# Expert mixture of a two-layer backbone: second product in column strips, nine weight slots, loops over three experts

## The chip, the cores and the metric

One core of one Trainium2 chip runs the whole program in float32. The metric is the device time of one execution in microseconds (us), the median of the runs.

## The reference

Two token groups go through two layers: 128 prompt tokens and 512 sample tokens, width 1024. Each layer is a mixer (layer 0: RG-LRU beside differential attention; layer 1: gated DeltaNet beside grouped-query attention), followed by an expert-choice mixture, which is what the change is about:

```python
def expert_choice_ffn(h, router_w, w1, w3, w2):
    B, T, D = h.shape
    n = B * T
    cap = max(1, EC_CAPACITY_FACTOR * n // N_EXPERTS)
    xf = h.reshape(n, D)
    aff = jax.nn.softmax(jnp.dot(xf, router_w).astype(jnp.float32), axis=-1)
    gate, idx = lax.top_k(aff.T, cap)
    xe = xf[idx]
    hid = jax.nn.silu(jnp.einsum('ecd,edf->ecf', xe, w1)) * jnp.einsum('ecd,edf->ecf', xe, w3)
    ye = jnp.einsum('ecf,efd->ecd', hid, w2) * gate[..., None].astype(h.dtype)
    out = jnp.zeros_like(xf).at[idx.reshape(-1)].add(ye.reshape(-1, D).astype(xf.dtype))
    return out.reshape(B, T, D)
```

There are 16 experts with hidden width 512. Each picks 64 of the 512 sample tokens and 16 of the 128 prompt tokens, so 80 rows for both groups together. Its three weights are 2 MB each, 6 MB for one expert and 192 MB for the 32 experts of the two layers.

## The kernel before

Both groups are worked on together: activations lie transposed in `xT` and `hT`, 128 partitions by 8 blocks of 640 tokens. PSUM is used as four pairs of banks, `pairs`, taken in turn (`take`, `filled`, `release`, `emptied`, L168 to L188): pair `p` of the array named `PSUM` has a semaphore for full and one for free. Each engine's order is written out by hand, at the end of `build`.

**Route** (`route_pe` L1358, `route_act` L1450, `route_dve` L1475, `route_pool` L1507). TensorE computes the logits, then turns `hT` back into token rows, five tiles of 128 rows; ScalarE copies them (L359, called by L1457) to `hrow`, which holds all five. TensorE also turns the affinities (L1396). VectorE then selects the top 64 and 16 of each expert, eight at a time (L1495 to L1497). GpSimd waits for all five tiles and stores them to DRAM (`h_rows`) with one DMA (L1510). Gates and indices are turned once more (L1421, L1422) and copied (L1502, L1505). In layer 1 the residual rows go out the same way, through `xrow`, which is the same place.

**Experts** (`moe_pe` L1519, `moe_act_run` L1591, `moe_dve` L1617, `moe_pool` L1650). GpSimd gathers an expert's 80 rows (L1659) into one of two `xe`. TensorE turns them (L1544, 8 matmuls), ScalarE copies them (L1596) to `xeT`. The first products (L1561) go with 64 weight columns stationary and the 80 tokens moving, in two column strips of the array: 128 calls, which the trace records as 256 matmuls, since a float32 product is two passes. SiLU (L1600) and VectorE's multiplication (L1627) give `hid`. The second product (L1573) has the 80 tokens of `hid` stationary and 512 columns of `w2` moving, for two halves and four blocks of the hidden width: 8 calls, 16 records. Its result is scaled by the gates (layer 0: half on ScalarE L1607, half on VectorE L1636; layer 1: VectorE L1632) into one of two `ye`, and GpSimd scatters it with an accumulating DMA (layer 0 L1689; layer 1 L1681 and L1683), each one waiting until the one before has landed.

All engines but GpSimd run this as a loop over two experts; TensorE's and ScalarE's loops go seven times and experts 14 and 15 are written out behind them, so that no rows are turned for a seventeenth.

**Weights.** `ring` has three slots of 2 MB, the arena three more (slots 3 to 5). SyncE's queue (`load_stream` L1704) issues every weight in one order. The first expert's three go out right behind the second half of the output projection's weights (L1720); the second expert's three when the ring's slots have been read (`experts_stream` L1738); from then on a weight of expert i is loaded (`load_expert` L1725, the DMA is at L1737) when expert i-2 has used that slot. Also on this queue, behind the first projection weights, are the tables of the later stages (`setup_late_dma` L302), among them eight DMAs for `cst64` (L311), and `sdel` (L315), which only layer 1 uses.

Of the kernel before, what the change touches and what calls it, by code (L numbers as in the profile page):

```python
# [78 lines left out]
def build(nc, io, outs):  # L79
    with ExitStack() as ctx:  # L80
# [20 lines left out]
        cst64 = sb("cst64", [P, len(BLOCKS), CK])  # L101
        rope = sb("rope", [P, ST, HD])
# [5 lines left out]
        dk_c = sb("dk_c", [P, 512])  # L108
        dv_c = sb("dv_c", [P, 512])
        late256 = sb("late256", [P, 256])  # L110
        csil = sb("csil", [P, 256])[:, :].rearrange("p (k c) -> p k c", c=32)
        gk_c, gv_c = late256[:, 0:128], late256[:, 128:256]
        sdel = sb("sdel", [P, 8, P])
# [3 lines left out]
        AR = 23480  # L117
# [3 lines left out]
        C64 = {n: cst64[:, i, :] for i, n in enumerate(BLOCKS)}  # L121
# [14 lines left out]
        hflat = hT[:, :, :].rearrange("p k t -> p (k t)")  # L136
        rows = ar(0, NT, D)

# [100 lines left out]
        slot_of, slot_uses = {}, [0] * 6  # L239
        last_in_slot = {}  # L240
        loads = []
        for l in range(2):
# [6 lines left out]
            base = list(slot_uses)  # L249
            for s in range(6):  # L250
                slot_uses[s] += NE // 2
                slot_of["exp", l, s] = base[s]
# [3 lines left out]
        slots = [ring[:, s, :] for s in range(3)] + [ar(4096 * s, 4096) for s in range(3)]  # L256
        w_here = [S(f"w_here{s}") for s in range(6)]
# [44 lines left out]
        def setup_late_dma(act):  # L302
# [5 lines left out]
            for c, parts in ((0, ((0, 0, 1), (1, 2, 4), (3, 7, 19))),  # L308
                             (CK, ((0, 0, 1), (1, 3, 4), (2, 2, 3), (3, 13, 19), (9, 7, 13)))):
                for i, a, b in parts:  # L310
                    act.dma_start(cst64[c:c + CK, i:i + b - a, :],  # L311
                                  io["consts"][a:b, c:c + CK, c:c + CK].rearrange("n p m -> p n m")).then_inc(q, 16)
            act.dma_start(dk_c[:, :], io["cache_diff_k"][0, 0].rearrange("t h c d -> t (h c d)")).then_inc(q, 16)
            act.dma_start(dv_c[:, :], io["cache_diff_v"][0, 0].rearrange("t h d -> t (h d)")).then_inc(q, 16)
            act.dma_start(sdel[:, :, :], io["state_delta"][0, 0].rearrange("r h k v -> k (r h) v")).then_inc(q, 16)  # L315
# [15 lines left out]
        LATE_ALL = 16 * (19 + 8)  # L331
# [104 lines left out]
        def setup_pool(g):  # L436

            g.wait_ge(S("zeroed"), 1)
            filled(g, ("mod_rows", 3))
            for half, tiles in enumerate((slice(0, 2), slice(2, NT))):  # L440
                n = (2, NT - 2)[half]
                g.dma_start(DR["m"].rearrange("(t p) d -> p t d", p=P)[:, tiles, :],
                            zeros.unsqueeze(1).broadcast_to((P, n, D))).then_inc(S(f"y_room{half}"), 16)
# [8 lines left out]
        MOD_RAW = 21920  # L452
# [17 lines left out]
        def mod_turn_pe(pe, i, pair=None):  # L470
# [4 lines left out]
            for f in range(4):  # L475
                last = pe.transpose(ps[:, f * P:f * P + P], mrow[i % 2][:, f * P:f * P + P], ident)
            finish(last, u)

        def mod_act(act, i):
# [3 lines left out]
            release(copy(act, mrow[i % 2], filled(act, u)[:, 0:512]), u)  # L483
# [98 lines left out]
        sq = ar(20000, 2, T)  # L582
        ssum = ar(21280, T)
        rstd = ar(19300, T)
# [22 lines left out]
        diag5 = ar(20000, T)  # L607
# [267 lines left out]
        def layer0_act(act, step):  # L875
# [14 lines left out]
            act.wait_ge(S("y_room0"), 16)  # L890
            act.wait_ge(S("y_room1"), 16)
# [26 lines left out]
        def layer0_dve(v, step):  # L918
# [20 lines left out]
            v.wait_ge(S("y_room0"), 16)  # L939
            v.wait_ge(S("y_room1"), 16)  # L940
# [403 lines left out]
        lg = ar(18700, NT, NE)  # L1344
        logits4 = ar(18800, T)
        affT = logits4[0:NE, :]
        g16 = ar(19500, CAP)[0:NE, :]
        i16 = ar(19600, CAP)[0:NE, :].bitcast(U32)
        i16f = ar(19700, CAP)[0:NE, :]
        gateT = ar(19968, NE)[0:CAP, :]  # L1350
        idxT = ar(19984, NE)[0:CAP, :].bitcast(U32)
        idx_p = ar(19900, NE)[0:CAPP, :].bitcast(U32)
        hrow = ar(12800, NT, D)
        rows_m = ar(12800, NT, D)
        xrow = ar(12800, NT, D)

        grow = ar(17920, D)

        def route_pe(pe, l):
# [1606 lines left out]
```

## Time and profile before

| what | value |
|---|---|
| median of 3 runs | 1740.22 us (1737.58 to 1748.21) |
| the profiled execution | 1748.13 us, of which 1745.9 us are the span |
| TensorE busy | 1603.1 us, 92% of the span, mean granted clock 0.963 |
| ScalarE / VectorE / GpSimd busy | 430.3 / 627.4 / 248.5 us |
| the two expert stages | 504.8 to 779.3 us and 1457.9 to 1733.4 us |
| DMA bytes in all | 324.84 MB |

The profile is of one execution; durations below are its own. "Busy" of TensorE is when a matmul is in flight, not how full the array is. The chain of waits is the sequence of work that ended last. In the rows an arrow reads "output <- inputs", `x` is a count, brackets give the idle time before and what ended it, `PE` is TensorE, `PEld` its weight loads, `SPq` the queue of SyncE.

### The profile page before, as it was taken

What the parts mean: (1) busy time and instruction counts of PE and PEld (TensorE: products, weight loads), DVE (VectorE), ACT (ScalarE), POOL (GpSimd) and SP (SyncE); (2) the same over time, 40 slices, a digit from 0 to 9 for tenths busy, and PEclk for the clock granted to TensorE, in tenths of its full rate; (3) what the DMA queues carried; (4) which work ended last, traced back from release to release, by engine and by line L of the source; (5) the groups of instructions that cost most, each with busy time, mean ns of one, the idle gap of its engine ahead of it and who ended that gap; (6) DMA issues with size and microseconds to landing.
All of it is one profiled execution on the core that took longest, in us unless ns stands there. A gap on an engine that the chain in (4) does not pass through costs nothing.

```text
span 1745.9 us, 37958 instructions
## 1 busy us (share of the span) xinstructions
PE 1603.1 (92%) x16751; PEld 1036.2 (59%) x16751; DVE 627.4 (36%) x1279; ACT 430.3 (25%) x726; POOL 248.5 (14%) x251
## 2 busy tenths in 40 slices
PE   5999989999879999999999989888889958999997
PEld 2554435655447676766655468667675536676764
DVE  3543584641530000003049546644462171111110
ACT  3245414530401111103010245432231041100100
POOL 0000000000001111100000036155540001122211
PEclk9999999999979999997999999999999988999998
DMA  9635444031579999984121100011115126999995
GB/s 340 207 129 193 145 151 103 1 145 48 212 295 366 380 385 393 383 293 137 48 97 49 52 1 2 1 51 51 51 51 205 49 109 232 373 375 387 381 386 189
DMA packets 89167, 324.84 MB, mean 186 GB/s; under 512 B 10836, under 2 KB 16584, under 8 KB 80872
## 3 DMA queue, kind: packets, MB, share of 16 engines
q1 hardware_dynamic: 75296, 284.67, 43.1%
q0 software_dynamic: 9456, 32.65, 6.9%
q10 hardware_dynamic: 4312, 6.03, 1.0%
q8 instruction: 80, 1.31, 0.3%
q14 instruction: 23, 0.19, 0.0%
HBM read 301.17 MB, written 22.16 MB: 185 GB/s over the span
## 4 chain that ended last, share of the span: by engine, by line
PE 69%; DVE 7%; DMA 4%; issue 3%; ACT 1%; POOL 0%; POOLq 0%; ACTq 0%; DVEq 0%; SPq 0%
PE pairs L223 19%; PE pairs L1561 14%; PE pairs L1573 11%; DMA ring<-in_exp_w 3%; PE pairs L1544 2%; PE pairs L1236 2%; PE pairs L345 1%; PE pairs L2063 1%; PE pairs L2043 1%; PE pairs L1250 1%; PE pairs L2270 1%; PE pairs L2026 1%; PE pairs L1781 1%; PE pairs L734 1%; PE pairs L2281 1%
## 5 line engine op out<-in xcount | busy, mean ns | idle before, releaser
L223 PE MATMUL pairs<-hT,ring 128*128 128x128 f32 (+1 forms) x1120 | 306.1, 435 | 2.2 <-ACT hT L359 2.2
L223 PEld LDWEIGHTS pairs<-hT,ring 128*128 128x128 f32 x1120 | 170.3, 192 | 138.5 <-issue 138.4
L359 ACT ACTIVATE arena<-pairs 128x512 f32<-128x512 f32 (+6 forms) x212 | 124.0, 603 | 392.2 <-PE pairs L223 126.5
L223 PE MATMUL pairs<-ring,hT 128*128 128x512 f32 (+1 forms) x448 | 178.4, 557 | 0.0
L1561 PEld LDWEIGHTS pairs<-arena 128*64 128x64 f32 x4096 | 145.9, 139 | 15.4 <-issue 15.3
L1561 PE MATMUL pairs<-arena 128*64 128x80 f32 x4096 | 149.1, 235 | 3.4 <-issue 2.4
L1561 PEld LDWEIGHTS pairs<-arena,ring 128*64 128x64 f32 x4096 | 142.9, 137 | 13.9 <-issue 13.9
L1561 PE MATMUL pairs<-arena,ring 128*64 128x80 f32 x4096 | 145.8, 233 | 0.8 <-issue 0.6
L223 PEld LDWEIGHTS pairs<-ring,hT 128*128 128x128 f32 x448 | 84.4, 190 | 90.1 <-issue 87.1
L1573 PE MATMUL pairs<-ring,arena 128*80 128x512 f32 x256 | 112.8, 593 | 1.1 <-DMA ring<-in_exp_w 1.1
L1627 DVE TENSOR_TENSOR arena<-hT,pairs 128x160 f32<-128x160 f32 x64 | 20.6, 321 | 259.1 <-PE pairs L1561 259.1
L1573 PE MATMUL pairs<-arena 128*80 128x512 f32 x256 | 112.6, 592 | 0.8 <-DMA arena<-in_exp_w 0.8
L1573 PEld LDWEIGHTS pairs<-ring,arena 128*80 128x80 f32 x256 | 37.6, 152 | 64.2 <-issue 64.0
L1573 PEld LDWEIGHTS pairs<-arena 128*80 128x80 f32 x256 | 37.7, 152 | 63.6 <-issue 63.6
L359 DVE COPY arena<-pairs 128x512 f32<-128x512 f32 (+7 forms) x37 | 25.2, 704 | 127.2 <-PE pairs L223 120.7
L1323 DVE SCALAR_TENSOR_TENSOR xT<-pairs,modt,xT 128x512 f32<-128x512 f32 x24 | 18.0, 750 | 141.5 <-PE pairs L223 124.6
L1600 ACT ACTIVATE hT<-pairs 128x320 f32<-128x320 f32 x32 | 14.0, 438 | 213.5 <-PE pairs L1561 213.5
L465 PE MATMUL pairs<-ring,csil 128*32 128x512 f32 x320 | 46.4, 706 | 21.5 <-DMA ring<-in_w_mod 12.9
L1632 DVE SCALAR_TENSOR_TENSOR hT<-pairs,arena 80x1024 f32<-80x1024 f32 x16 | 20.5, 1280 | 125.7 <-PE pairs L1573 125.7
L1596 ACT ACTIVATE arena<-pairs 128x640 f32<-128x640 f32 x32 | 22.5, 704 | 173.4 <-PE pairs L1544 173.4
L1659 POOL DMA_INDIRECT hT<-h_rows,arena x32 | 29.6, 926 | 235.2 <-PE pairs L1544 190.3
L345 PE MATMUL pairs<-cst 128*128 128x512 f32 x110 | 59.5, 686 | 3.7 <-ACT arena L359 2.1
(390 smaller groups left out, 2129.7 us busy)
## 6 DMA issues: line engine op xcount, KB each, us to landing
arena<-in_exp_w SPq DMA_DIRECT2D x48, 2048.0 KB, 19.2
ring<-in_exp_w SPq DMA_DIRECT2D x48, 2048.0 KB, 21.1
ring<-in_w_mod SPq DMA_DIRECT2D x24, 2048.0 KB, 8.1
ring<-in_w_in_ab SPq DMA_DIRECT2D x5, 2048.0 KB, 13.4
ring<-in_w_in_cd SPq DMA_DIRECT2D x5, 2048.0 KB, 7.8
ring<-in_w_out SPq DMA_DIRECT2D x4, 2048.0 KB, 10.9
h_rows<-arena POOLq DMA_DIRECT2D x2, 2560.0 KB, 10.1
arena<-moe_rows ACTq DMA_DIRECT2D x4, 640.0 KB, 6.5
```

The source lines that it names most:

```text
L223: last = pe.matmul(out, lhs(k), rhs(k), start=(k == 0), stop=(k == KD - 1))
L345: pe.matmul(ps[:, 0:512], ident, cst[:, 0:4, :].rearrange("p a b -> p (a b)"), start=True, stop=True)
L359: return eng.activation(dst, src, ACT.Copy) if eng is nc.scalar else eng.tensor_copy(dst, src)
L465: last = pe.matmul(ps[32 * q:32 * q + 32, 0:512], csil[:, k, :], w[:, k, :], start=(j == 0), stop=(j == 1))
L1236: pe.matmul(ps[:, 0:512], q, k[:, 0:512], start=True, stop=True)
L1544: last = pe.transpose(ps[:, o:o + CAP], xe[par][:, k::KD], ident[0:CAP, 0:CAP])
L1561: last = pe.matmul(lin_of(j, f)[c:c + 64, :], w[:, k, f * P + c:f * P + c + 64], rhs, start=(k == 0), stop=(k == KD - 1))
L1573: last = pe.matmul(PSUM[0:CAP, 3, 512 * half:512 * half + 512], hid[par][:, f, :], w2[:, f, 512 * half:512 * half + 512], start=(f == 0), ...
L1596: act.activation(xeT[par], ps, ACT.Copy).then_inc(pair_free[0], 1)
L1627: v.tensor_tensor(hid[par][:, f, :], slu[par][:, f, :], lin[1][:, h], ALU.mult)\
L1632: v.scalar_tensor_tensor(out=ye[par], in0=PSUM[0:CAP, 3, :], scalar=gateT[:, bass.ds(i, 1)], in1=grow[0:CAP], op0=ALU.mult, op1=ALU.mult). ...
L1659: g.indirect_dma_start(xe[e % 2], None, DR["h", l], off(e)).then_inc(S(f"gathered{e % 2}"), 16)
```

## The change

- **Second product in strips.** The 64 sample rows and the 16 prompt rows are multiplied apart. Sample: 64 columns of `hid` stationary, 512 columns of `w2` moving, the two halves in two column strips of 64 (8 calls). Prompt: 16 columns stationary, 256 moving, in four strips of 32 (16 calls). The outputs so lie on other partitions; the gates and, in layer 1, the residual gate rows (`gate_s`, `gate_p`, `grow_s`, `grow_p`) are laid out to match, by six small matmuls in place of one transposition, and pair 3 is filled and freed twice per expert. Layer 0: sample on ScalarE, two instructions, prompt on VectorE, four. Layer 1: all six on VectorE.
- **Nine slots in three sets.** The arena gives six slots. Five weights (expert 0, two of expert 1) go out with the output projection's, the sixth when the rows are stored, the ring's three as before, now for expert 2. A weight of expert i is loaded when expert i-3 has used the slot. Three `xe` and three `ye`; one `xeT`, one `hid`, one `slu`.
- **Loops over three experts**, five times, and expert 15 behind them. A body is 3 x (128 + 8 + 8 + 16) calls on TensorE where it was 2 x (128 + 8 + 8).
- **Rows through three buffers.** Each tile of rows is stored by a DMA of its own; the fourth copy waits until the first tile has landed, the fifth for the second, and the residual rows of layer 1 go on in turn. The gathers wait for the indices alone and for the stores.
- **Layer tables share homes.** `rope`, `dk_c`, `dv_c`, `cst64`, `sdel` and the route's small tensors move into the arena. `cst64`, `sdel` and again `rope` are loaded at the start of layer 1, behind the third projection weight on SyncE's queue; VectorE, TensorE and GpSimd wait for them.

The core of the diff:

```diff
-        AR = 23480
+        AR = 27264
...
+        dk_c, dv_c = ar(25216, 512), ar(25728, 512)
+        rope = ar(26240, ST, HD)
+        sdel = ar(23480, 8, P)
+        cst64 = ar(25216, len(BLOCKS), CK)
...
+        SETS = ((3, 4, 5), (6, 7, 8), (0, 1, 2))
+        IN_SET = (6, 5, 5)
+        slot_of, slot_uses = {}, [0] * 9
...
+        LATE_ALL = 16 * (10 + 8)
+
+
+        def layer1_consts_dma(sp):
+            q = S("consts_here")
+            sp.dma_start(rope, io["rope"].rearrange("(t p) n -> p t n", p=P)).then_inc(q, 16)
+            for c, parts in ((0, ((0, 0, 1), (1, 2, 4), (3, 7, 19))),
+                             (CK, ((0, 0, 1), (1, 3, 4), (2, 2, 3), (3, 13, 19), (9, 7, 13)))):
+                for i, a, b in parts:
+                    sp.dma_start(cst64[c:c + CK, i:i + b - a, :],
+                                 io["consts"][a:b, c:c + CK, c:c + CK].rearrange("n p m -> p n m")).then_inc(q, 16)
+            sp.dma_start(sdel, io["state_delta"][0, 0].rearrange("r h k v -> k (r h) v")).then_inc(q, 16)
+
+        def consts_here(eng):
...
+        row_of = lambda n: ar(20480 + D * (n % 3), D)
+        row_uses = [0] * 3
+        row_use = {}
+        for l in range(2):
+            for n in (range(5), range(7))[l]:
+                row_uses[n % 3] += 1
+                row_use[l, n] = row_uses[n % 3]
+
+        def row_landed(eng, l, n):
+            eng.wait_ge(S(f"row_stored{n % 3}"), 16 * row_use[l, n])
...
-            pe.transpose(ps[0:CAP, 0:16], g16, ident[0:NE, 0:NE])
-            last = pe.transpose(ps[0:CAP, 16:32], i16f, ident[0:NE, 0:NE])
+            pe.transpose(ps[0:CAP, 16:32], i16f, ident[0:NE, 0:NE])
             if l == 1:
 
-                last = pe.transpose(ps[0:CAPP, 32:48], i16f[:, CAPS:CAP], ident[0:NE, 0:NE])
+                pe.transpose(ps[0:CAPP, 32:48], i16f[:, CAPS:CAP], ident[0:NE, 0:NE])
+
+
+            for c in range(2):
+                pe.matmul(ps[CAPS * c:CAPS * c + CAPS, 0:16], g16[:, 0:CAPS], ident[0:NE, 0:NE], start=True, stop=True)
+            for q in range(4):
+                last = pe.matmul(ps[32 * q:32 * q + 32, 512:528], g96[:, CAPS:CAPS + 32], ident[0:NE, 0:NE],
+                                 start=True, stop=True)
             finish(last, u)
             if l == 1:
                 residual_rows((3, 4))
...
-                release(copy(act, hrow[:, t, :], filled(act, u)), u)
+                if t >= 3:
+                    row_landed(act, l, t - 3)
+                release(copy(act, row_of(t), filled(act, u)), u)
...
-                act.wait_ge(S("h_stored"), 32)
                 for t in range(NT):
                     u = ("xr", t)
-                    release(copy(act, xrow[:, t, :], filled(act, u)), u)
+                    row_landed(act, 1, 2 + t)
+                    release(copy(act, row_of(5 + t), filled(act, u)), u)
...
-        xe = [hflat[0:CAP, 1024 * i:1024 * i + 1024] for i in range(2)]
-        ye = [hflat[0:CAP, 2048 + 1024 * i:3072 + 1024 * i] for i in range(2)]
-        xeT = [ar(20000 + 640 * i, 2, 4 * CAP) for i in range(2)]
-        hid = [ar(21280 + 320 * i, FT, CAP) for i in range(2)]
-        slu = [hflat[:, 4096 + 320 * i:4416 + 320 * i].rearrange("p (f t) -> p f t", f=FT) for i in range(2)]
-
-
-        PER = (1, 1, 2, 1)
+                g.dma_start(DR["h", l][t * P:t * P + P, :], row_of(t)).then_inc(S(f"row_stored{t % 3}"), 16)
+            if l == 1:
+                for t in range(3):
+                    emptied(g, ("xr", t))
+                    g.dma_start(outs["y_sample"][0][t * P:t * P + P, :], row_of(5 + t))\
+                        .then_inc(S("out_room0") if t == 2 else S(f"row_stored{(5 + t) % 3}"), 16)
+
+
+        xe = [hflat[0:CAP, 1024 * i:1024 * i + 1024] for i in range(3)]
+        ye = [hflat[0:CAP, 3072:4096], hflat[0:CAP, 4096:5120], ar(25856, D)[0:CAP, :]]
+        xeT = ar(24576, 2, 4 * CAP)
+        hid = ar(25216, FT, CAP)
+        slu = ar(25536, FT, CAP)
+
+
+        PER = (1, 1, 2, 2)
...
-                for f0, f1 in ((0, 2), (2, FT)):
-                    pe.wait_ge(pair_free[2], i * 2 + (base[2] + f1 // 2))
-                    for half in range(2):
-                        for f in range(f0, f1):
-                            last = pe.matmul(PSUM[0:CAP, 3, 512 * half:512 * half + 512], hid[par][:, f, :],
-                                             w2[:, f, 512 * half:512 * half + 512], start=(f == 0), stop=(f == FT - 1))
+                for f in range(FT):
+                    if f % 2 == 0:
+                        pe.wait_ge(pair_free[2], i * 2 + (base[2] + f // 2 + 1))
+                    for h in range(2):
+                        last = pe.matmul(y_sample[h], hid[:, f, 0:CAPS], w2[:, f, 512 * h:512 * h + 512],
+                                         start=(f == 0), stop=(f == FT - 1))
+                last.then_inc(pair_full[3], 1)
...
+                for f in range(FT):
+                    for q in range(4):
+                        last = pe.matmul(y_prompt[q], hid[:, f, CAPS:CAP], w2[:, f, 256 * q:256 * q + 256],
+                                         start=(f == 0), stop=(f == FT - 1))
                 last.then_inc(pair_full[3], 1)
...
-            with pe.Fori(0, NE // 2 - 1) as i:
-                expert(i * 2, 0, i * 2 + 1)
-                expert(i * 2 + 1, 1, i * 2 + 2)
-            expert(NE - 2, 0, NE - 1)
-            expert(NE - 1, 1, None)
+            with pe.Fori(0, NE // 3) as r:
+                for p in range(3):
+                    expert(r, p)
+            expert(NE // 3, 0, True)
...
+                act.wait_ge(pair_full[3], i * 2 + (base[3] + 1))
+                act.wait_ge(S(f"y_room{p}"), r * 16 + 16)
+                for h in range(2):
+                    ins = act.activation(ye[p][0:CAPS, 512 * h:512 * h + 512], y_sample[h], ACT.Copy,
+                                         scale=gate_s[64 * h:64 * h + 64, bass.ds(i, 1)])
+                ins.then_inc(pair_free[3], 1)
...
+                    v.wait_ge(pair_full[3], i * 2 + (base[3] + 1))
+                    v.wait_ge(S(f"out_room{p}"), r * 32 + 16)
+                    for h in range(2):
+                        q = slice(64 * h, 64 * h + 64)
+                        ins = v.scalar_tensor_tensor(out=ye[p][0:CAPS, 512 * h:512 * h + 512], in0=y_sample[h],
+                                                     scalar=gate_s[q, bass.ds(i, 1)], in1=grow_s[q], op0=ALU.mult,
+                                                     op1=ALU.mult)
+                    ins.then_inc(pair_free[3], 1)
+                v.wait_ge(pair_full[3], i * 2 + (base[3] + 2))
+                if l == 0:
+                    v.wait_ge(S(f"y_room{p}"), r * 16 + 16)
+                for q in range(4):
+                    t = slice(32 * q, 32 * q + CAPP)
+                    out, g = ye[p][CAPS:CAP, 256 * q:256 * q + 256], gate_p[t, bass.ds(i, 1)]
+                    if l == 1:
+                        ins = v.scalar_tensor_tensor(out=out, in0=y_prompt[q], scalar=g, in1=grow_p[t], op0=ALU.mult,
+                                                     op1=ALU.mult)
+                    else:
+                        ins = v.tensor_scalar(out, y_prompt[q], g, None, ALU.mult)
+                ins.then_inc(pair_free[3], 1)
...
-                if e >= 2:
-                    g.wait_ge(pair_full[0], base[0] + e - 1)
-                g.indirect_dma_start(xe[e % 2], None, DR["h", l], off(e)).then_inc(S(f"gathered{e % 2}"), 16)
+                if e >= 3:
+                    g.wait_ge(pair_full[0], base[0] + e - 2)
+                g.indirect_dma_start(xe[e % 3], None, DR["h", l], off(e)).then_inc(S(f"gathered{e % 3}"), 16)
...
                         sp.wait_ge(S("caches"), (48, 96)[c[1]])
-                        for j in range(3):
-                            load_expert(sp, c[1], 0, 0, j, False)
+                        for p, j in ((0, 0), (0, 1), (0, 2), (1, 0), (1, 1)):
+                            load_expert(sp, c[1], 0, p, j, False)
...
+        def rows_stored(sp, l):
+            if l == 0:
+                for t in range(2, NT):
+                    row_landed(sp, 0, t)
+            else:
+                for p in range(3):
+                    sp.wait_ge(S(f"out_room{p}"), 16)
+            load_expert(sp, l, 0, 1, 2, False)
+
         def experts_stream(sp, l, prev):
-            load = lambda *a: load_expert(sp, l, *a)
+            if l == 0:
+                rows_stored(sp, l)
             for j in sorted(range(3), key=lambda j: chunks[l].index(prev[j])):
                 read_by_now(sp, prev[j])
-                load(1, 1, j, False)
-            with sp.Fori(1, NE // 2) as i:
-                for par in range(2):
+                load_expert(sp, l, 0, 2, j, False)
+            if l == 1:
+                rows_stored(sp, l)
+            with sp.Fori(1, NE // 3) as r:
+                for p in range(3):
                     for j in range(3):
-                        load(i * 2 + par, par, j, True)
+                        load_expert(sp, l, r, p, j, True)
+            for j in range(3):
+                load_expert(sp, l, NE // 3, 0, j, True)
```

## Rows read from the trace of the kernel before

**Rows 1.** The page's first line: the span.

```profile
span 1745.9 us, 37958 instructions
```

**Rows 2.** Chain of waits, layer 0's experts: start us, us, what.

```profile
552.58 6.87 PE pairs L1573 x16
559.45 9.00 PE pairs L1561 x256
...
585.37 1.05 PE pairs L1544 x8
```

**Rows 3.** Stretches of one expert: busy times, PEclk, DMA share, GB/s.

```profile
569.50:586.42 16.92, 16.92 (x282) 12.12 (x280) 1.39 (x3) 3.11 (x4) 2.33 (x2) 1.00 1.02 378
...
1673.00:1692.53 19.53, 17.68 (x283) 12.43 (x283) 1.93 (x3) 1.85 (x3) 3.65 (x3) 1.00 1.01 377
```

**Rows 4.** Layer 0's first load of expert 2, W1: issue and time to landing.

```profile
L1737 SPq DMA_DIRECT2D arena<-in_exp_w x1: 347/347/347, 512.5 to 512.5; - x1
...
DMA to landing us min/median/max: 8.7/8.7/8.7
```

**Rows 5.** Layer 0's last load, W2 of expert 15, the same.

```profile
L1737 SPq DMA_DIRECT2D ring<-in_exp_w x1: 384/384/384, 745.7 to 745.7; - x1
...
DMA to landing us min/median/max: 22.4/22.4/22.4
```

**Rows 6.** Layer 1's last load, W2 of expert 15, the same.

```profile
L1737 SPq DMA_DIRECT2D ring<-in_exp_w x1: 384/384/384, 1699.8 to 1699.8; - x1
...
DMA to landing us min/median/max: 23.6/23.6/23.6
```

**Rows 7.** Timeline of TensorE: 16 matmuls in four strips, and what follows.

```profile
81.83 1.92 PE L465 MATMUL pairs<-ring,csil 128*32 128x512 f32 x16
83.68 8.92 PE L223 MATMUL pairs<-hT,ring 128*128 128x512 f32 x32
```

**Rows 8.** The page's DMA queue of instructions: packets, MB, share.

```profile
q8 instruction: 80, 1.31, 0.3%
```

**Rows 9.** Stretch 1110 to 1327 us, code without a loop: TensorE's records.

```profile
1110.00:1327.00 217.00, 183.06 (x3855) 144.18 (x3850) 113.79 (x193) 72.76 (x137) 101.10 (x116) 0.98 0.13 43
```

**Rows 10.** DMA of the same stretch: the queue of instructions.

```profile
q8 instruction: 30, 0.49, 0.9%
```

**Rows 11.** All DMA queues from 560 to 700 us, inside layer 0's loop.

```profile
q1 hardware_dynamic: 6410, 48.65, 86.5%
q0 software_dynamic: 1568, 5.31, 15.3%
```

**Rows 12.** Timeline of TensorE: the loop's first turn, and the code behind it.

```profile
524.56 6.58 PE L1561 MATMUL pairs<-arena,ring 128*64 128x80 f32 x182
531.78 2.84 PE L1561 MATMUL pairs<-arena,ring 128*64 128x80 f32 x74 [0.64 <-issue]
...
751.56 3.81 PE L1561 MATMUL pairs<-arena 128*64 128x80 f32 x103 [0.54 <-issue]
```

**Rows 13.** Timeline of TensorE: work that follows an idle time of about 3 us.

```profile
24.41 1.93 PE L465 MATMUL pairs<-ring,csil 128*32 128x512 f32 x16 [3.51 <-DMA ring<-in_w_mod]
...
31.88 3.64 PE L465 MATMUL pairs<-ring,csil 128*32 128x512 f32 x16
...
44.20 2.05 PE L712 MATMUL pairs<-hT,ring 128*128 128x512 f32 x2 [3.33 <-ACT hT L661]
...
504.78 11.93 PE L1561 MATMUL pairs<-arena 128*64 128x80 f32 x256 [1.04 <-ACT arena L1596]
```

**Rows 14.** Timeline of layer 0's route: row copies 2 to 5, affinities turned.

```profile
466.51 3.77 ACT L359 ACTIVATE arena<-pairs 128x1024 f32<-128x1024 f32 x4
...
471.75 0.71 PE L1396 MATMUL pairs<-cst,arena 128*16 128x128 f32 x5
```

**Rows 15.** DMA issues: a store of one row tile's size, quiet queues, us to landing.

```profile
out_new_state_delta<-sdel POOLq DMA_DIRECT2D x1, 512.0 KB, 3.9
```

**Rows 16.** Timeline of SyncE's queue at the start.

```profile
36.94 10.63 SPq L311 DMA_DIRECT2D cst<-in_consts  x8
```

**Rows 17.** Timeline of VectorE: the last expert's scaling in layer 1.

```profile
1733.50 1.28 DVE L1632 SCALAR_TENSOR_TENSOR hT<-pairs,arena 80x1024 f32<-80x1024 f32 x1 [6.80 <-PE pairs L1573]
```

More of the change, by code:

```diff
@@ L248, in build @@
                 last_in_slot[s] = c
[L249 to L252, printed above, removed]
+            for p, three in enumerate(SETS):
+                for s in three:
+                    slot_of["exp", l, s] = slot_uses[s]
+                    slot_uses[s] += IN_SET[p]
             loads.append((("experts", l), None, dict(last_in_slot)))
@@ L255, in build @@
                 last_in_slot[s] = ("experts", l)
-        slots = [ring[:, s, :] for s in range(3)] + [ar(4096 * s, 4096) for s in range(3)]
-        w_here = [S(f"w_here{s}") for s in range(6)]
+        slots = [ring[:, s, :] for s in range(3)] + [ar(4096 * s, 4096) for s in range(6)]
+        w_here = [S(f"w_here{s}") for s in range(9)]
         def chunk_src(c):
@@ L439, in setup_pool @@
             filled(g, ("mod_rows", 3))
-            for half, tiles in enumerate((slice(0, 2), slice(2, NT))):
-                n = (2, NT - 2)[half]
+            for part, tiles in enumerate((slice(0, 2), slice(2, 4), slice(4, NT))):
+                n = (2, 2, 1)[part]
                 g.dma_start(DR["m"].rearrange("(t p) d -> p t d", p=P)[:, tiles, :],
-                            zeros.unsqueeze(1).broadcast_to((P, n, D))).then_inc(S(f"y_room{half}"), 16)
+                            zeros.unsqueeze(1).broadcast_to((P, n, D))).then_inc(S(f"y_room{part}"), 16)
         mrow = [ar(22360 + 512 * i, 512) for i in range(2)]
         modsum = sm[:, 616:624]
-        MOD_RAW = 21920
+        mrow += [ar(25856 + 512 * i, 512) for i in range(2)]
+        mrow_of = lambda i: mrow[i % 2 + (2 if i >= 14 else 0)]
+        MOD_RAW = 26944
         def mod_rows_pe(pe, i, pair=None):
@@ L482, in mod_act @@
             u = ("mod_rows", i)
[L483 removed]
+            release(copy(act, mrow_of(i), filled(act, u)[:, 0:512]), u)
         def late_mod_rows(pe, i, j):
@@ L889, in layer0_act @@
             lru_root_act(act, 2)
-            act.wait_ge(S("y_room0"), 16)
-            act.wait_ge(S("y_room1"), 16)
+            for part in range(3):
+                act.wait_ge(S(f"y_room{part}"), 16)
             read_R_one(act, 0, 2, qkv_of(2), 0)
@@ L938, in layer0_dve @@
             lru_scan_dve(v, step, 3)
-            v.wait_ge(S("y_room0"), 16)
-            v.wait_ge(S("y_room1"), 16)
+            for part in range(3):
+                v.wait_ge(S(f"y_room{part}"), 16)
             read_R_one(v, 0, 2, qkv_of(2), 1)
@@ L1447, in beside_first_act @@
                 u = ("grow", g)
-                r = (slice(0, CAPS), slice(CAPS, CAP))[g]
-                release(copy(act, grow[r], filled(act, u)[r]), u)
+                ps = filled(act, u)
+                n, w = ((2, 512), (4, 256))[g]
+                for q in range(n):
+                    r = slice(P // n * q, P // n * (q + 1))
+                    ins = copy(act, (grow_s, grow_p)[g][r], ps[r, w * q:w * q + w])
+                release(ins, u)
         def route_act(act, step, l):
@@ L1786, in outputs_sp @@
         def outputs_sp(sp, n_out):
-            for par in range(2):
-                sp.wait_ge(S(f"out_room{par}"), 16 + 32 * NE // 2)
+            for p in range(3):
+                sp.wait_ge(S(f"out_room{p}"), 16 + 32 * IN_SET[p])
             sp.wait_ge(S("caches"), 16 * n_out)
```

189 lines of the change are left out of this document (89 added, 100 removed).

## The prediction

> **What bounds the kernel now.** I read the page first: a span of 1745.9 us [rows 1], with TensorE busy in 92% of it, so the order of reading is the chain of waits, then stretches of one expert, then the weights' DMA. In the chain the experts are TensorE and nothing else: 9.00 us of first products, 1.05 of turned rows, 6.87 of second product, together 16.92 us [rows 2]. A stretch of one expert shows TensorE busy in 16.92 of 16.92 us at the full clock, and the DMA share at 1.02 with it [rows 3]. So two limits lie close together. The reader should see how close: the first of layer 0's 42 loads inside the stage lands at 512.5 + 8.7 = 521.2 [rows 4], the last at 745.7 + 22.4 = 768.1 [rows 5]. That is 246.9 / 41 = 6.0 us for a weight and 18.1 for an expert, longer than TensorE's 16.92. The loads fall behind by 1.1 us per expert and are in time only because they begin ahead. In layer 1 the lead runs out: the last four stretches are 4.0 us longer in all than 4 x 16.92, the worst 19.53 [rows 3], and about 3.5 of it is waiting for weights.
>
> **Strips.** A record of the second product takes 6.87 / 16 = 0.429 us for 512 columns [rows 2]. The first products have 80 columns, alone 0.429 x 80 / 512 = 67 ns, and take 9.00 / 256 = 35 ns: two strips run beside each other at 1.9 times the speed. The sample part has 16 records of 512 columns in two strips: 16 x 0.429 / 1.9 = 3.6 us. The prompt part has 32 records of 256 columns in four strips. Sixteen such records of 512 columns take 83.68 - 81.83 = 1.85 us [rows 7], 0.116 each, so 32 at half the length are 1.85 us. Sum 5.45 instead of 6.87: 1.42 less for an expert, 45.4 for 32. Bounds: perfect overlap 5.15 (55 less); no overlap of the prompt's strips 3.6 + 32 x 0.215 = 10.5 (116 more). I take 5.45, since both rows are of the same forms of instruction.
>
> **Loads.** One more expert is at hand when the stage begins, so the stream is three loads or 18.1 us shorter. Layer 0's last load lands at 750.0. TensorE wants it at about 772.2 - 15 x 1.42 = 750.9: no wait. In layer 1 it lands at 1699.8 + 23.6 - 18.1 = 1705.3 [rows 6]; TensorE, freed of its 3.5 us of waits, wants it at 1726.3 - 21.3 - 3.5 = 1701.5, so 3.8 us may come back, if nothing else slows TensorE. The sixth arena load goes into a gap ahead of the stage and is wanted a whole expert later; bounds 0 and 6.0. One `xeT`, `hid` and `slu` cost nothing: each is written again only after TensorE's next product, and the copy to `xeT` has the second product of 5.45 us as its cover. Without that cover it would be 0.7 us per expert.
>
> **Loop bodies.** This is the term that I can't read off directly. Instructions are fetched in pieces: 80 packets, 1.31 MB [rows 8], 16 KB each. In code without a loop 3855 matmuls and 3850 weight loads [rows 9] take 30 packets [rows 10]: 257 records each. A record is an instruction, a packet 256 of them. The old body is 2 x 280 x 2 = 1120 and some waits: it touches five packets. From 560 to 700 us, four turns of the loop, the answer has no instruction queue at all [rows 11]: five packets and the one ahead stay. The new body is 3 x (256 + 8 + 16 + 32) x 2 = 1872, with its waits about 1900: 7.4 packets, so it touches eight or nine, and the one ahead makes nine or ten. If that is more than is kept, the loop's head is gone at each of the 4 jumps back in a layer, 8 in all.
>
> What a jump would cost: in straight code through the first products a packet lasts 256 / (512 / 9.0) = 4.5 us, and TensorE still runs dry for 0.64 and 0.54 us [rows 12]. So a fetch takes about 5.1 to 5.2 us while the weights stream. At a jump nothing has been asked for ahead; TensorE works off what it was given. That is between nothing and the whole second product of 5.45, so the stall is between 0 and 5.2; I take 3.5, the queue holding about the prompt part. Then the clock: of four idle times of 2.7 to 3.5 us, three were followed by half clock. 16 records took 3.64 us in place of 1.93, two took 2.05, and layer 0's first products, behind 2.7 us of idle and a short burst, took 11.93 in place of 9.0; after 3.51 us of idle it held [rows 13]. So 3/4 of 2.9 = 2.2 us. A jump costs 5.7, eight cost 45.6. Bounds for the whole: 0 (all kept) and 8 x (5.2 + 2.9) = 65 plus refetching.
>
> Which value? The trace bounds what is kept from below by six packets; that nine are kept no row shows. A store in powers of two that holds six and not nine is eight, and eight is just too small for body and look-ahead. I take the miss.
>
> [...]
>
> **Rows.** In layer 0 tile 0 is copied at 465.4 and its store lands no sooner than 3.9 us later [rows 15], at 469.3. Four copies run from 466.51 to 470.3 [rows 14]: the fourth tile waits 0.9, the fifth until tile 1 has landed (467.5 + 3.9 = 471.4) and ends at 472.3. The turned affinities at 471.75 need that pair, so 0.6 us later on the path through the selection; bounds 0 and 6, if stores land in 10. In layer 1 they take another pair: 0. The gates' six small matmuls for one add 0.3, indices copied ahead of gates give 0.2 back. Sum for all: +1.0.
>
> **Scaling.** Behind the last product VectorE has four narrow instructions for one of 1.28 us [rows 17]: between -0.3 and +0.5, taken as 0; the sample part is done beside the prompt product. If it were not hidden inside the loop, pair 3 would be late by under 3 us of the 10 it has.
>
> **Tables.** SyncE issues eight fewer DMAs, 10.63 us [rows 16], at the start, and some 16 us more at layer 1's. TensorE waits for neither stream: at the start it has the first projection, in layer 1 that of over 170 us. Cost 0; if that cover were gone, up to 16.
>
> **Sum.** Strips -45.4, layer 1's waits -3.5, rows and gates +1.0: -47.9. Eight jumps +45.6. Together -2.3; the loads' limit is then not reached. The profiled execution of 1748.1 (2.2 outside its span) would be 1745.8. The median stands 7.9 below it, so 1740.2 - 2.3 = 1738.
>
> **Rivals.**
> 1. The body stays: no jump costs. -47.9 + 3.8 from the loads' limit = -44: 1696. For it: nothing in the loop of before ever missed. Against: it was smaller by 750 instructions.
> 2. Slower: the miss also pushes out what follows. Place: layers' loops, every packet of every turn is fetched again, so each expert's first products run dry once more, 3 x 0.6 = 1.8 us a turn, 14.4 in eight. 1738 + 14.4 = 1752. It decides if the fetched head takes the place of the next packet. For it: a queue that is refilled in order would do so. Against: in the old loop kept packets were found and not fetched again.
> 3. The prompt's four strips run two by two: 3.7 for 1.85 us, +59 on any case. With the body staying 1755, with the miss 1797. Against: rows 7.
>
> **How the numbers follow.** Forecast 0.38, rival 1 0.32, rival 2 0.20, rival 3 0.10. The forecast's own range is 1720 to 1752 (clock held at all jumps: -17.6; stalls of 5.2 us: +13.6). About 1%, 17 us, is what a measurement tells from no change. Faster by more: rival 1 and the forecast's lower tail (0.08), 0.40. Slower by more: rival 3 and a quarter of rival 2, with half of that tail, 0.16. The rest 0.44. The range must hold rival 1 and most of rival 2: 1688 to 1762.
>
> **What would show it.** The second product: 3.6 and 1.85 us by their lines. Instruction packets inside 560 to 700: none for rival 1, one or two per turn for the forecast, seven or eight for rival 2. Every third expert's first products behind an idle time of some 3 us and at half clock; the stage's stretches 15.5, 15.5, 21 us. Landing times that shrink, not grow. Wrong would be: gaps at other experts, a wait for rows in the selection above 2 us, or a start of layer 1 that waits for tables.

## The result and the profile after

The changed kernel takes 1815.41 us (median of 4, 1813.46 to 1815.72), the kernel before 1744.22 beside it (4 runs, 1737.58 to 1749.46). The ratio is 1.0407, 95% interval 1.0374 to 1.0439: slower by 4.1%. The forecast was 1738, the range 1688 to 1762, and "slower" had 0.16. The range missed.

The page of the changed kernel: the span [rows 1], the queue of instructions [rows 8], and the first products by line (form, count, busy, mean ns, idle before).

```profile
span 1813.6 us, 40314 instructions
...
q8 instruction: 158, 2.59, 0.6%
...
L1611 PE MATMUL pairs<-arena 128*64 128x80 f32 x5632 | 228.5, 247 | 77.0 <-issue 76.0
...
L1611 PE MATMUL pairs<-arena,ring 128*64 128x80 f32 x2560 | 93.2, 233 | 8.3 <-issue 8.2
```

The packets are 158 where they were 80, and TensorE waits 84.2 us for "issue", for nothing that the profile shows, ahead of first products. Before it was 3.0 us. The chain of waits, layer 0, from the end of the loop's first turn on [rows 2]:

```profile
556.87 5.07 issue
561.93 4.34 PE pairs L1611 x72
566.28 0.87 issue
567.15 4.64 PE pairs L1611 x127
571.79 2.14 issue
573.93 2.17 PE pairs L1611 x57
576.10 1.04 PE pairs L1594 x8
577.14 3.58 PE pairs L1623 x16
580.72 1.85 PE pairs L1628 x32
582.58 9.00 PE pairs L1611 x256
...
605.45 1.51 issue
```

The sample part takes 3.58 us and the prompt part 1.85, as forecast. But TensorE stands still for 5.07 us behind the jump back, and again where a packet of instructions ends: 72 matmuls with their weight loads are 144 instructions, the 127 behind them 254, one packet of 256. The good and the bad stretch, as [rows 3]:

```profile
582.51:597.99 15.48, 15.48 (x316) 12.12 (x312) 2.57 (x6) 2.51 (x4) 2.33 (x2) 1.00 0.94 309
561.93:620.80 58.87, 48.93 (x937) 37.55 (x937) 7.71 (x18) 8.81 (x13) 7.01 (x7) 0.96 0.99 356
```

The middle expert runs at 15.48 us in place of 16.92. A whole turn of three, with the jump, takes 58.87 where three at that pace would be 46.4. The DMA queues in 560 to 700 us, where [rows 11] has no instruction queue:

```profile
q1 hardware_dynamic: 5754, 44.73, 83.8%
q0 software_dynamic: 1344, 4.59, 13.3%
q8 instruction: 21, 0.34, 1.0%
```

21 packets in 140 us are nine for each turn of 59.5: the whole body is fetched again every time. Layer 1, the second turn's start (TensorE's timeline), has it worse, since its body begins elsewhere in a packet: 19 matmuls, and the next packet is missing already.

```profile
1544.71 1.36 PE L1611 MATMUL pairs<-arena 128*64 128x80 f32 x19 [4.97 <-issue]
1550.25 10.82 PE L1611 MATMUL pairs<-arena 128*64 128x80 f32 x237 [4.18 <-issue]
```

The stages, from TensorE's timelines (first L1561 or L1611 to the end of the last second product):

| kernel | layer 0 | between | layer 1 | behind | span |
|---|---|---|---|---|---|
| before | 274.5 | 678.6 | 275.5 | 12.6 | 1745.9 |
| changed | 302.4 | 681.8 | 310.4 | 14.2 | 1813.6 |

Of the 67.7 us, 62.7 are in the two expert stages.

### The profile page after: what moved, and what is told of

Same layout as the page of the kernel before. It is cut to its first block, busy times and chain, and to the rows that moved or that the text cites. A ratio compares the mean times of both kernels' runs of the same rounds, so it can differ in the third digit from the quotient of the medians.

```text
span 1813.6 us, 40314 instructions
## 1 busy us (share of the span) xinstructions
PE 1588.8 (88%) x17797; PEld 1051.5 (58%) x17797; DVE 680.9 (38%) x1411; ACT 437.5 (24%) x742; POOL 253.6 (14%) x263
## 4 chain that ended last, share of the span: by engine, by line
PE 69%; DVE 7%; issue 7%; ACT 1%; DMA 1%; POOL 0%; POOLq 0%; ACTq 0%; DVEq 0%
PE pairs L225 18%; PE pairs L1611 17%; PE pairs L1623 6%; PE pairs L1628 3%; PE pairs L1594 2%; PE pairs L1251 2%; PE pairs L358 1%; PE pairs L2154 1%; PE pairs L2134 1%; PE pairs L1265 1%; PE pairs L2360 1%; PE pairs L2117 1%; PE pairs L2371 1%; PE pairs L749 1%; DVE arena L1535 1%
## 5 line engine op out<-in xcount | busy, mean ns | idle before, releaser
L1611 PE MATMUL pairs<-arena 128*64 128x80 f32 x5632 | 228.5, 247 | 77.0 <-issue 76.0
L1611 PEld LDWEIGHTS pairs<-arena 128*64 128x64 f32 x5632 | 221.5, 149 | 89.7 <-issue 89.6
L1685 DVE TENSOR_TENSOR arena<-arena,pairs 128x160 f32<-128x160 f32 x64 | 20.6, 321 | 350.1 <-PE pairs L1611 350.1
L1611 PE MATMUL pairs<-arena,ring 128*64 128x80 f32 x2560 | 93.2, 233 | 8.3 <-issue 8.2
L1611 PEld LDWEIGHTS pairs<-arena,ring 128*64 128x64 f32 x2560 | 90.4, 137 | 13.8 <-issue 13.8
L1623 PE MATMUL pairs<-arena 128*64 128x512 f32 x352 | 83.1, 599 | 0.5 <-issue 0.3
L480 PE MATMUL pairs<-ring,csil 128*32 128x512 f32 x320 | 46.4, 705 | 17.4 <-DMA ring<-in_w_mod 8.8
L663 ACT ACTIVATE arena<-xT 128x640 f32<-128x640 f32 x32 | 23.4, 736 | 155.6 <-DVE xT L1341 136.3
L2083 POOL TENSOR_TENSOR arena<-arena,sm 128x640 f32<-128x640 f32 (+1 forms) x40 | 43.1, 1081 | 89.2 <-DVE sm L2050 89.2
L2786 POOL TENSOR_TENSOR arena<-ring,arena 128x256 f32<-128x256 f32 x60 | 44.0, 749 | 82.4 <-DVE ring L2681 51.3
L1656 ACT ACTIVATE arena<-pairs 128x320 f32<-128x320 f32 x32 | 14.0, 438 | 159.0 <-PE pairs L1611 158.9
L1623 PEld LDWEIGHTS pairs<-arena 128*64 128x64 f32 x352 | 25.8, 136 | 40.1 <-issue 36.5
```

Of the source, the lines that this page charges most:

```text
L480: last = pe.matmul(ps[32 * q:32 * q + 32, 0:512], csil[:, k, :], w[:, k, :], start=(j == 0), stop=(j == 1))
L1611: last = pe.matmul(lin_of(j, f)[c:c + 64, :], w[:, k, f * P + c:f * P + c + 64], rhs, start=(k == 0), stop=(k == KD - 1))
L1623: last = pe.matmul(y_sample[h], hid[:, f, 0:CAPS], w2[:, f, 512 * h:512 * h + 512], start=(f == 0), stop=(f == FT - 1))
L1656: act.activation(slu, lin[0], ACT.Silu).then_inc(pair_free[1], 1)
L2083: g.tensor_tensor(p, p, rsum(j, e).broadcast_to((P, n)), ALU.mult).then_inc(S("g_norm"), 1)
L2786: g.tensor_tensor(am64(j), a64(j), over_heads(C64[f"level{e}{s}"]), ALU.mult).then_inc(S(f"dl_am{e}"), 1)
```

## The experiments

**Is it the fetch, and is it the jump?** The first run (x1) writes TensorE's loop out, the others keep it. Theory A is the miss of a body too large to stay.

```diff
-            with pe.Fori(0, NE // 3) as r:
+            for r in range(NE // 3):
```

> TensorE's loop over three experts is written out (15 experts in straight code, no jump on TensorE; all other engines keep their loops). Theory A (the body of three does not stay in the instruction memory: each jump back waits for the head's fetch and every packet is fetched again behind it): no idle time of 5 us at every third expert any more, each packet still fetched once, ahead of its use, with an idle time of 0.6 to 1.2 us in each expert's first products; 1815 less 8 times about 11 us of jumps and their half clock, 1725 to 1765 us. Theory B (the strips' instructions are too many per microsecond for the fetch, with or without a jump): the idle times stay and move to all experts, 1800 us or more. Theory C (not the fetch at all: gathers or row waits that come once per turn): unchanged, 1810 to 1820.

Measured: 1731.41 us (4 runs), ratio 0.9923 [0.9894, 0.9952]: inside A's range, and below the kernel of before. Its page:

```profile
q8 instruction: 141, 2.31, 0.5%
...
L1611 PE MATMUL pairs<-arena 128*64 128x80 f32 x5632 | 207.9, 235 | 17.4 <-issue 16.5
...
L1611 PE MATMUL pairs<-arena,ring 128*64 128x80 f32 x2560 | 93.7, 233 | 8.6 <-issue 8.6
```

Almost as many packets (141 against 158) cost 25.1 us of waiting in place of 84.2. So B falls: the fetch nearly keeps up in straight code. C falls too, since the other engines still loop by three. The packets' number is not the price; what costs is the jump back and what follows it. The packet for the loop's head was not there ahead of the jump: around the first one of layer 0 in the changed kernel, instruction packets move at 552.7 and at 559.0 us, the second 2.15 us after the last product's end at 556.87, and TensorE goes on at 561.93.

**Which size stays?** In x2 the body is made smaller at equal work: where f is 0, all 128 columns of weights in one call.

```diff
+                            if f == 0:
+                                last = pe.matmul(lin_of(j, f), w[:, k, f * P:f * P + P], rhs,
+                                                 start=(k == 0), stop=(k == KD - 1))
+                                continue
                             for c in range(0, P, 64):
```

> Smaller body, same work: for the first of four hidden blocks the first products take all 128 weight columns in one call in place of two of 64, 16 calls less per product pair and expert, 64 instructions less: about 1713 in the body in place of 1905, 6.7 packets of 256 in place of 7.4. Theory A with a store of eight packets: the body with the one ahead fits, no instruction packets inside the loops, 1815 less about 108 us = 1705 to 1720 us (32 wide records per expert cost 0.2 to 0.5 us more). Theory A with a store of fewer: as the changed kernel, 1805 or more. Theory B: 1800 or more.

Measured: 1836.02 us, ratio 1.0518 [1.0478, 1.0558], 22 packets in 560 to 700 us. A miss of mine twice over. The body of 1713 instructions did not stay, and the wide records are dear (TensorE's timeline):

```profile
523.78 2.01 PE L1611 MATMUL pairs<-arena 128*128 128x80 f32 x16
525.72 3.54 PE L1615 MATMUL pairs<-arena 128*64 128x80 f32 x96
```

A wide one takes 2.01 / 16 = 0.125 us, against 0.037 for one in strips, of which two do its work: by these 1.7 us more for an expert, by the pace of an expert (17.31 us in x7 below, 15.48 in strips alone) 1.8, not 0.2 to 0.5.

The run with half of the edit (x3, `if f == 0 and j == 0`):

> As the one before, but for W1 alone: about 1809 instructions in the body, 7.07 packets, so that it touches eight or nine. Theory A with a store of eight: the packets of every turn come back, as in the changed kernel, 1800 to 1820 us; with a store of nine or more it stays like the one before, 1705 to 1720. An in-between time would say that only part of the body is fetched again.

1811.88 us in one run, inside the range for a store of eight, with 22 packets in the same 140 us. Refetched, as in the changed kernel.

**A hint for the jump.** In x4, `hint_back_edge=True` on TensorE's loop alone:

```diff
-            with pe.Fori(0, NE // 3) as r:
+            with pe.bass.Fori(0, NE // 3, engines=bass.OrderedEngineSet([pe.engine]), hint_back_edge=True) as r:
```

```profile
1503.92 0.90 PE L1611 MATMUL pairs<-arena 128*64 128x80 f32 x18 [2.75 <-issue]
1508.88 10.66 PE L1611 MATMUL pairs<-arena 128*64 128x80 f32 x238 [4.06 <-issue]
```

The same body stays in one layer and not in the other. What differs is its place, which the stops behind the jump show. In layer 0 of the changed kernel TensorE runs dry behind 72 matmuls (561.93): with their weight loads and a wait some 145 of the body's 1905 instructions lie ahead of the first packet boundary (1905 is my count, 1872 and the waits; the exit of x5 below gives 1904). The other 1760, at 256 a packet, need 6.9 packets, so eight are touched. In layer 1 it does so behind 18 matmuls (1503.92 above; 19 in the changed kernel), 38 instructions or so, and 1867 need 7.3: nine are touched, and nine packets move from 1500.9 to 1554.0, the turn between the jumps of 1503.92 and 1564.56. That gave theory D, an estimate from these counts which the next runs test: eight packets are kept; without a hint the packet behind the body is fetched ahead and needs one of the eight, with it not. The four runs (x5 to x7 and x9) have `head_slot={pe.engine: n}` in the same call, which is to lay the loop's first instruction at place n of a packet; the stops in x5 and x9 agree with it.

| run | body | head | hint | touched | packets a turn |
|---|---|---|---|---|---|
| x5 | 1905 | 0 | yes | 8 | none |
| x6 | 1905 | 0 | no | 8 + 1 ahead | 9 |
| x7 | 1713 (wide) | 0 | no | 7 + 1 ahead | none |
| x9 | 1905 | 208 | yes | 9 | 9 |

> The hint of the run before, and the loop's first instruction laid at the start of a packet of 256. Theory D (eight packets are kept; the fetch ahead behind the body takes one of the eight unless the hint sends it elsewhere): a body of about 1905 from the start of a packet touches eight, in both layers, where layer 1's now touches nine (head 39 instructions ahead of a boundary) and layer 0's eight. So no instruction packets inside either loop; 1700 to 1722 us, and the loads' limit shows as short waits for weights. Theory E (the hint helped layer 0 by chance of timing, the place in the packet has nothing to do with it): layer 1 still refetches, about 1770.

1712.09 us (5 runs, 1707.28 to 1717.68), ratio 0.981 [0.9783, 0.9837]: it beats both kernels. Its span, its first products, and TensorE's timeline in the loop and at its exit:

```profile
span 1710.2 us, 40326 instructions
...
L1611 PE MATMUL pairs<-arena 128*64 128x80 f32 x5632 | 207.1, 237 | 8.0 <-issue 6.3
```

```profile
571.06 9.07 PE L1611 MATMUL pairs<-arena 128*64 128x80 f32 x256
...
742.64 2.71 PE L1611 MATMUL pairs<-arena 128*64 128x80 f32 x72
747.68 8.39 PE L1611 MATMUL pairs<-arena 128*64 128x80 f32 x184 [2.33 <-issue]
```

The last line is the other side of the hint: behind the loop the code was not fetched ahead. Its packet moves at 745.3, the first since 547.2, and TensorE waits 2.33 us for it (4.30 in the run before). It also counts the body: 72 matmuls are 144 instructions behind the loop, and 8 x 256 - 144 is 1904.

> The changed kernel, its loop's head at the start of a packet, no hint. Theory D: eight touched and the one ahead are nine, so every turn still fetches all: 9 packets a turn, 1800 to 1825 us. If the place alone decides: 1700 to 1722.

1793.56 us in one run, 6 below the expected range; 21 packets in 560 to 700 us. The place alone does not do it. The whole run has 155 packets, x5 has 83: the 72 between them are nine for each of eight jumps, one more than the eight that the body touches. The ninth fits the block behind the body, for which x5 waits at its exit and the next run does not.

> The body of about 1713 instructions of the second run, its head at the start of a packet, no hint. It touches seven; with the one ahead eight. Theory D: no packets inside the loops, 1836 less about 85 to 105 = 1731 to 1751 us. If a jump without a hint always misses in bodies above some size under seven packets: 1825 or more, 8 to 9 packets a turn.

1752.58 us in one run, 2 above the expected range, no packet in either loop, 83 us below the same code without the place (that one touched eight with the one ahead as ninth). It waits for no fetch at its exit: from 557.2 to 772.1 us no instruction packet moves, so the packet behind the body had come with the first turn. The 32 experts take 555.0 us, 17.3 each, the price of the wide records and nothing else.

> A control for the run of 1712 us: same instructions and same hint, but the loop's head at slot 208 of a packet, so that 48 instructions lie ahead of the first boundary and the rest, 1857, needs 7.3 packets: nine touched in both layers. Theory D: nine packets a turn in both layers, both stages as long as layer 1's was with the hint alone (303 us in place of 257), 1790 to 1810 us. If the hint or the loop's branch over the padding did it: about 1712.

1810.20 us in one run, 21 packets in 140 us in both layers, stages of 303.9 and 306.5 us. TensorE runs dry behind 22 matmuls (558.51), 44 of the 48 instructions that place 208 leaves ahead of the boundary. Same instructions, same hint, other place: 98 us. The time is at the upper end of the expected range.

**What a fetch costs.** In x10 `load_expert` in the loop, from the fourth expert of a layer on (78 of the 96 weights, not "from the seventh expert weight on" as the expectation says), brings a quarter of the columns; the rest of each weight, and with it the value of the two layers' output, is left out.

```diff
+            if wait:
+                n = w.shape[2] // 4
+                dst, src = dst[:, :, 0:n], src[:, :, 0:n]
```

> The changed kernel with smaller weight transfers: from the seventh expert weight on, each load brings only a quarter of its columns (the others keep old values), 0.5 MB in place of 2. Instructions, waits and order are the same. Theory F (a fetch is slow because its packet stands behind the weights in the same DMA engines): still 9 packets a turn, but the idle time at the jump falls from 5.1 us to 2 or less and the ones behind it go; 1815 less 40 to 90 us. Rival G (a fetch has a latency of its own, whatever else is moved): idle times as before, 5 us and 2 us, 1800 us or more.

1756.17 us in one run. A turn takes 50.7 us for 59.5, with the same 158 packets in all. Layer 0, second and third turn:

```profile
606.17 2.71 PE L1611 MATMUL pairs<-arena 128*64 128x80 f32 x72 [2.53 <-issue]
609.50 4.64 PE L1611 MATMUL pairs<-arena 128*64 128x80 f32 x127 [0.62 <-issue]
614.64 2.17 PE L1611 MATMUL pairs<-arena 128*64 128x80 f32 x57 [0.50 <-issue]
...
656.92 2.71 PE L1611 MATMUL pairs<-arena 128*64 128x80 f32 x72 [2.66 <-issue]
```

F holds for half: idle times at the jump of 5.2 in the mean fall to 2.6 (2.33 to 2.87), those of 2.1 in layer 0 to 0.5 and 0.6. In the two turns shown the clock stays whole (the 72 matmuls take 2.71, not 4.34), elsewhere it does not: in layer 1's turns the granted clock is 0.78 from 1510 to 1525.5 us, and all first products are busy for 308.7 us, between the changed kernel's 321.7 and the 298.3 of the run of 1712 us. The 2.6 that remain are the fetch itself or the rest of the traffic: the DMA share is 0.54 in the turn from 606.17 to 656.92 us. That was not separated.

The rows also show that an idle time is not simply a fetch less the work ahead of it. With 2.5 us at the jump, the packets behind it still come 0.62 and 0.50 late, although 2.71 and 4.64 us of matmuls cover them. What these half microseconds are stays open.

**One part alone: strips in the kernel of before (x8).** The second product, gates and scaling of the change; loop over two, six slots, rows and tables as before.

```diff
-                            last = pe.matmul(PSUM[0:CAP, 3, 512 * half:512 * half + 512], hid[par][:, f, :],
-                                             w2[:, f, 512 * half:512 * half + 512], start=(f == 0), stop=(f == FT - 1))
+                        last = pe.matmul(y_sample[h], hid[par][:, f, 0:CAPS], w2[:, f, 512 * h:512 * h + 512],
+                                         start=(f == 0), stop=(f == FT - 1))
...
+                        last = pe.matmul(y_prompt[q], hid[par][:, f, CAPS:CAP], w2[:, f, 256 * q:256 * q + 256],
+                                         start=(f == 0), stop=(f == FT - 1))
```

> One part of the change alone: the second product in strips, with its gates and scaling, in the kernel of before (loop over two, six slots, rows and tables as before). Body about 1273 instructions, five or six packets and one ahead: stays. TensorE alone would give 45 us less, 1700. By the loads' limit the last weight lands no sooner than before (768.1 and 1723.4), so the stages end 5.45 us behind that, 5.8 and 4.5 us earlier than before: 1734, range 1725 to 1742, with waits for weights of 1 to 2 us per expert in the later experts.

1752.09 us (9 runs, 1740.2 to 1755.94), ratio 1.0031 [1.0009, 1.0053]: nothing gained. Its timeline, layer 0, one expert:

```profile
668.78 4.65 PE L1573 MATMUL pairs<-arena 128*64 128x80 f32 x128
675.09 4.65 PE L1573 MATMUL pairs<-arena 128*64 128x80 f32 x128 [1.66 <-DMA arena<-in_exp_w]
679.67 1.11 PE L1556 MATMUL pairs<-cst,hT 80*128 80x80 f32 x8
681.75 3.65 PE L1585 MATMUL pairs<-arena 128*64 128x512 f32 x16 [0.97 <-DMA arena<-in_exp_w]
```

No instruction packets, but W3 late by 1.66 us and W2 by 0.97: TensorE has caught up with the weights. By its waits it stands 35.1 us for them in all (10.3 + 9.4 + 9.3 + 6.1), against 1.9 in the kernel before: most of the 45 that the strips save. The stages are 3.9 and 3.4 us shorter, where 5.8 and 4.5 were expected; the rest of the miss is not in them. The stretch between the stages was 686.5 us in this profile, against 678.6, at a lower granted clock in places (0.93 against 0.98 from about 1265 to 1335 us). In the other kernels' profiles it lay anywhere from 675.7 to 690.3. Whether the strips have a part in it stays open.

## Why the prediction was wrong

**Right.** The strips: 5.43 us measured for 5.45, a pace of 15.48 for 15.5. The loads' limit: with the loop mended, short waits for weights appear at the end of both stages, 1.1 us in layer 0 (I had none) and 2.2 in layer 1 (3.8). Rows through three buffers: the fourth copy waits 0.16 us and the fifth 1.08, and the affinities are turned at 471.89 in place of 471.75, so 0.1 us later for the 0.6 forecast. The sum of +1.0 is too small to be tested: the stage begins at 504.94 in place of 504.78, and at 502.91 to 505.94 in the other kernels' profiles. Tables: no wait for them shows, and the 3.2 us more between the stages are within what that stretch does by itself. The count of packets, 7.4 for the body, and the miss as such. That the store holds eight was a guess between powers of two; the runs fit it (eight packets stay in x5, nine do not in x9).

**Wrong, the main step: "What a jump would cost".** Three terms of it, by the changed kernel against the mended one, x5 (spans 1813.6 and 1710.2, 103.4 us):

- The stall at the jump was put at 3.5 us, with TensorE working off what it had been given. The eight are 4.87 to 5.66, 5.2 in the mean, 41.8 together for 28: about the upper bound which I had given. That bound was a fetch of 5.1 to 5.2, read as 4.5 us of matmuls and 0.6 of idle time in straight code. The agreement is partly luck: in x10 a packet of first products behind a jump still takes 4.64 + 0.50 us, and the stall at the jump is 2.5. So how much of a fetch the queued work covered is not known; only the stall is.
- The rest of the body was taken as kept. It is not. Nine packets come back in every turn (21 in 140 us, turns of 59.5). That is rival 2, which I gave 0.20. But its price was read from straight code, 0.6 us for each expert. Behind a jump 127 matmuls of 4.64 us are followed by 2.14 of waiting, 6.8 for a packet where straight code showed 5.1. That a lead of one packet is lost at the jump would explain the direction; x10's half microseconds say that it is not the whole of it. The idle time away from the jumps is 84.2 - 41.8 = 42.4 us; the mended kernel has 7.4 in all. So it is 35 for eight turns, not 14.4.
- The clock: first products are busy for 321.7 us against 298.3, so 23.4 for half clock. I had 2.2 for a jump, 18; it is 2.9, since the clock fell behind each of them: granted 0.50 to 0.67 in the four heads of layer 0, 0.69 to 0.71 in the some 16 us behind the four jumps of layer 1.

76.8 of waiting (84.2 - 7.4) and 23.4 of clock are 100.2 of the 103.4.

What is kept was the open value, and the rows of before bounded it only from below. The runs give it: 1904 instructions on eight packets stay (x5) and on nine do not (x9). They show the total miss (nine packets a turn), not the order in which packets are dropped, so rival 2's queue that is refilled in order stays my conjecture: a store that drops what was used longest ago would miss the same nine. And here the loop that stays is better than the code written out, 1712 against 1731 us (x5 and x1).

**The range.** The text wrote down an upper bound of 65 us plus refetching for the jumps. 1738 - 45.6 + 65 + 14.4 is 1772, and the range ended at 1762. Even that bound would have been 44 us short, because its refetching had no upper bound of its own. The chances had a slip as well: rival 3, a quarter of rival 2 and half of the tail are 0.10 + 0.05 + 0.04 = 0.19 for "slower", not 0.16.

**Rival 1, had the body stayed:** 1696 forecast, 1712 measured. The strips' pace gives 46 us less in both stages, the mended kernel 34.4. The difference is the fetches of the loop's first turn and exit (10.2 us of "issue" in the stages against 3.0), the waits for weights (3.3 against 1.9) and 3.4 us more in busy first products. Behind the last product it is 14.1 us in place of 12.6, more than the 0.5 allowed: 0.7 are VectorE's four narrow instructions (1.97 for 1.28 us), the rest comes after GpSimd's scatter is issued.

**A reading.** The 19.53 us of [rows 3] are no expert's time: the stretch holds two waits for weights, 0.84 and 0.87. From one second product to the next the last experts take at most 18.37. The sums do not rest on it.

## What to carry over

A loop body is measured in instructions, and in the blocks that it touches from where it happens to begin: here eight blocks of 256 were kept, one of them for the block behind the body unless the jump was hinted (x5 and x7 fetch nothing inside the loop, x6 and x9 nine packets a turn). One too many and nine blocks came again on every turn, for 98 us (x9 against x5). Then align the head, hint the jump, cut the body, or do two of these: here the body of 1904 needed head and hint together (x5, against x4 and x6), the one of 1713 the head (x7, against x2). Look for the instruction queue inside the loop, which must be absent. Ask also whether a faster engine has data to work on: the strips alone, worth 45 us, made the two stages 7.3 us shorter, because the weights came no sooner, and the whole kernel no faster.

## What was not expected of the hardware

- A hinted jump leaves the code behind the loop unfetched: 2.33 to 4.30 us at the exit, where the loops without a hint that stay wait for none.
- 48 instructions' difference in place decides over 98 us (x5 and x9: places 0 and 208 of 256), with not one instruction changed.
- While weights fill the DMA engines (share 0.99) TensorE stands 4.9 to 5.7 us at each jump, and 2.3 to 2.9 at a share of 0.48 to 0.54 (x10), although the instruction packets are 1.0% of the engines' time (1.2% in x10).
- In first products with 80 moving columns, a record with 128 stationary columns takes 0.125 us, more than three of 64 columns in strips (0.037).
